# A two-layer encoder trunk with 32 experts: when the weights of the third expert pair, of the last pair and of the next gate are requested

**Profile.** One profiled execution on the slowest core, in us unless ns is written; L12 is line 12 of the kernel. 1 busy time (PEld: TensorE's weight loads), 2 busy tenths in 40 slices (PEclk: granted clock), 3 DMA queues, 4 the chain that ended last, 5 costly groups with the idle time before them and its releaser, 6 DMA issues.

```text
span 1416.6 us, 15433 instructions
## 1 busy us (share of the span) xinstructions
PE 1174.2 (83%) x5492; PEld 658.9 (47%) x5492; DVE 493.8 (35%) x997; ACT 347.6 (25%) x748; POOL 206.6 (15%) x273
## 2 busy tenths in 40 slices
PE   1998888998399877879959988889965997877896
PEld 1887555654333322224448875555543333222342
DVE  5235544723331211105252445454344211111243
ACT  4224444500011111113133334454010111111221
POOL 4002331010111111000020134201001111100001
PEclk8999999999599999999979998999976999999998
DMA  7101003041979999979000100033146999999701
GB/s 262 60 16 49 1 0 120 1 193 52 367 314 419 421 421 420 422 283 355 20 2 1 63 1 1 1 119 132 77 172 265 419 420 421 421 421 410 268 0 74
DMA packets 66763, 279.23 MB, mean 197 GB/s; under 512 B 16896, under 2 KB 17920, under 8 KB 41856
## 3 DMA queue, kind: packets, MB, share of 16 engines
q1 hardware_dynamic: 57472, 261.48, 46.0%
q0 software_dynamic: 9216, 16.80, 3.2%
HBM read 271.95 MB, written 23.07 MB: 208 GB/s over the span
## 4 chain that ended last, share of the span: by engine, by line
PE 63%; DMA 17%; DVE 8%; issue 4%; ACT 4%; SPq 3%; DVEq 0%; POOL 0%; ACTq 0%; POOLq 0%
DMA low<-in_w_up 13%; PE bank L1615 10%; PE bank L1569 8%; PE bank L1713 8%; PE bank L1377 7%; PE bank L1393 6%; PE bank L1632 4%; PE bank L1410 4%; PE bank L1421 3%; DMA high<-in_w_up 3%; PE bank L1700 2%; PE bank L1483 2%; PE bank L1491 2%; PE bank L1356 2%; ACT high L823 1%
## 5 line engine op out<-in xcount | busy, mean ns | idle before, releaser
L1713 PE MATMUL bank<-high,low 128*128 128x512 f32 x256 | 111.4, 593 | 3.0 <-DVE low L961 3.0
L1569 PE MATMUL bank<-low,high 128*128 128x512 f32 x256 | 112.9, 595 | 0.0
L1211 DVE TENSOR_TENSOR high<-high,bank 128x256 f32<-128x256 f32 x32 | 19.4, 605 | 264.4 <-ACT high L847 264.4
L944 DVE TENSOR_TENSOR w_lo<-low,w_hi 128x512 fp32r<-128x512 f32 (+1 forms) x80 | 56.2, 706 | 123.8 <-ACT w_hi L720 123.7
L1615 PE MATMUL bank<-low 128*64 128x512 f32 x384 | 88.3, 614 | 12.2 <-DMA low<-in_w_up 12.2
L1632 PE MATMUL bank<-low,high 128*64 128x512 f32 x352 | 80.4, 597 | 15.0 <-ACT high L849 15.0
L1615 PE MATMUL bank<-low,high 128*64 128x512 f32 x320 | 80.9, 663 | 14.2 <-DMA low<-in_w_up 14.2
L595 POOL TENSOR_TENSOR low<-low 128x128 f32<-128x128 f32 (+3 forms) x64 | 65.9, 1049 | 153.6 <-DVE low L1038 153.6
L1377 PE MATMUL bank<-w_hi,x_hi 128*128 128x336 f32 (+1 forms) x192 | 70.8, 369 | 18.3 <-DVE x_lo L980 10.2
L847 ACT ACTIVATE high<-bank 128x256 f32<-128x256 f32 x32 | 12.3, 384 | 296.0 <-PE bank L1615 296.0
L1713 PEld LDWEIGHTS bank<-high,low 128*128 128x128 f32 x256 | 48.0, 190 | 60.9 <-issue 57.4
(11 more groups left out here) (243 smaller groups left out, 1970.7 us busy)
## 6 DMA issues: line engine op xcount, KB each, us to landing
low<-in_w_gate SPq DMA_DIRECT2D x22, 2048.0 KB, 26.4
low<-in_w_up SPq DMA_DIRECT2D x22, 2048.0 KB, 31.5
low<-in_w_down SPq DMA_DIRECT2D x22, 2048.0 KB, 31.9
high<-in_w_gate SPq DMA_DIRECT2D x10, 2048.0 KB, 30.0
high<-in_w_up SPq DMA_DIRECT2D x10, 2048.0 KB, 35.6
high<-in_w_down SPq DMA_DIRECT2D x10, 2048.0 KB, 34.9
low<-in_w_in SPq DMA_DIRECT2D x6, 2048.0 KB, 13.8
low<-in_w_out SPq DMA_DIRECT2D x2, 4096.0 KB, 13.4
```

The source lines that it names most:

```text
L944: dve.tensor_tensor(unit_part(w_lo, k), unit_weights(k), unit_part(w_hi, k).bitcast(fp32), ALU.subtract).then_inc(lo_ready.sem, 1)
L1569: last = pe.matmul(ps(2 * (k % 2) + kind), oT[kind][:, m, t * P:(t + 1) * P], w_o[:, c, half * HALF:(half + 1) * HALF], start=(m == 0), st ...
L1713: last = pe.matmul(ps(6 + k % 2), xT[:, c, t * P:(t + 1) * P], w_g[:, c, cols], start=(c == 0), stop=(c == DC - 1))
```

**Starting point.**

| | before |
|---|---|
| time, median of 3 runs | 1412.34 us (1408.05 to 1417.85) |
| the profiled execution: its time | 1418.38 us |
| its span in the profile | 1416.6 us |
| TensorE matmul busy | 1174.2 us (83% of the span) |
| queue of hardware transfers | 261.48 MB, 46.0% of 16 engines' span |
| chain that ended last | TensorE 63%, DMA 17%, VectorE 8% |
| of it, transfers of w_up | 13% and 3% |
| loads of w_gate, w_up, w_down (low) | 2048 KB each, 26.4, 31.5, 31.9 us to landing |
| loads of w_pg | 2048 KB each, 19.7 us to landing |

**Reference program.**

```python
def hier_moe(x, w_rg, b_rg, w_re, b_re, w_gate, w_up, w_down):
    ...   # top-1 group, top-2 experts inside it, combine = their weights
    y = jnp.zeros_like(tf)
    for e in range(N_EXPERTS):
        hid = jax.nn.silu(t @ w_gate[e]) * (t @ w_up[e])
        y = y + combine[:, e:e + 1] * (hid @ w_down[e]).astype(jnp.float32)
    return y.astype(x.dtype).reshape(b, s, d)

for i in range(DEPTH):
    ...   # two kinds of attention
    h = h + mixed @ w_out[i]
    h = h + hier_moe(rmsnorm(h, g_moe[i]), w_rg[i], b_rg[i], w_re[i], b_re[i],
                     w_gate[i], w_up[i], w_down[i])
    gate = jax.nn.sigmoid((rmsnorm(h, g_ple[i]) @ w_pg[i]).astype(jnp.float32))
    h = h + (gate * (p[i] @ w_pe[i]).astype(jnp.float32)).astype(h.dtype)
return rmsnorm(h, g_final)
```

**Patch.** It does three things on the sync engine's queue. The loads of pair 2, the third pair, wait until the first two gathers of rows have landed. The gate and up weights of the last pair come as two parts, each with half of the eight chunks of both, and TensorE waits for each part ahead of its chunks. The two halves of the gate weights w_g are issued after the first and the second read-back, where they were issued ahead of all four, once the down matmuls of pair 14 were done.

```diff
-    gu_in = [Signal(f"gu_in{b}", 2 * 16 * uses[b]) for b in range(RING)]
+    gu_in = [Signal(f"gu_in{b}", 2 * 16 * (uses[b] - (b == (PAIRS - 1) % RING))) for b in range(RING)]
+    last_in = [Signal(f"last_in{k}", 2 * 16) for k in range(2)]
+    LAST = (PAIRS - 1) % RING
...
                 sp.wait_ge(wo_done.sem, wo_done.at(L, 2 * NT))
-                for n in range(1, RING):
-                    load_gate_up(n, n)
-                    load_down(n, n)
+                load_gate_up(1, 1)
+                load_down(1, 1)
+                for b in range(2):
+                    sp.wait_ge(x_got[b].sem, x_got[b].at(L, 16))
+                load_gate_up(2, 2)
+                load_down(2, 2)
...
-                for n in range(PAIRS // 6 * 6 + RING, PAIRS):
-                    sp.wait_ge(gu_done.sem, gu_done.at(L, n - RING + 1))
-                    load_gate_up(n, n % RING)
-                    sp.wait_ge(dn_done.sem, dn_done.at(L, n - RING + 1))
-                    load_down(n, n % RING)
+                sp.wait_ge(gu_done.sem, gu_done.at(L, PAIRS - RING))
+                for k in range(2):
+                    for j, of in enumerate((gate_v, up_v)):
+                        cols = slice(k * DC // 2 * DE, (k + 1) * DC // 2 * DE)
+                        to = slice((j * DC + k * DC // 2) * DE, (j * DC + (k + 1) * DC // 2) * DE)
+                        sp.dma_start(w_pair[LAST][:, :, to], of[L * PAIRS + PAIRS - 1][:, :, cols]).then_inc(last_in[k].sem, 16)
+                sp.wait_ge(dn_done.sem, dn_done.at(L, PAIRS - RING))
+                load_down(PAIRS - 1, LAST)
...
-                sp.wait_ge(dn_done.sem, dn_done.at(L, PAIRS - 1))
                 pg_v = io["w_pg"].rearrange("l (p c) n -> l p c n", c=DC)
-                for k in range(2):
-                    cols = slice(k * HALF, (k + 1) * HALF)
-                    sp.dma_start(w_g[:, :, cols], pg_v[L][:, :, cols]).then_inc(w_g_in[k].sem, 16)
...
                 for t in range(NT):
+                    if t:
+                        cols = slice((t - 1) * HALF, t * HALF)
+                        if t < 3:
+                            sp.dma_start(w_g[:, :, cols], pg_v[L][:, :, cols]).then_inc(w_g_in[t - 1].sem, 16)
                     if t == NT - 1:
                         sp.wait_ge(h_moe.sem, h_moe.at(L, 1))
                     sp.dma_start(back[t % 3], y_rows.rearrange("(a t p) d -> t p a d", a=2, p=P)[t]).then_inc(back_in[t].sem, 16)
...
-                def pair(n, nth, r, more):
+                def pair(n, nth, r, more, final=False):
...
-                    pe.wait_ge(gu_in[slot].sem, gu_in[slot].at(L, 32 * (nth + 1)))
+                    if not final:
+                        pe.wait_ge(gu_in[slot].sem, gu_in[slot].at(L, 32 * (nth + 1)))
                     for c in range(DC):
+                        if final and c % (DC // 2) == 0:
+                            part = last_in[c // (DC // 2)]
+                            pe.wait_ge(part.sem, part.at(L, 32))
...
-                    pair(n, n // RING, n % 6, n + 2 < PAIRS)
+                    pair(n, n // RING, n % 6, n + 2 < PAIRS, n == PAIRS - 1)
```

**Estimate beforehand.** The prediction took TensorE, then the stream of expert weights, to bound the expert stage. It summed 2 layers x (1.5 + 1.8) = 6.6 us, giving 1406 us, range 1398 to 1414.

**Effect.** Change in run time: -0.42%.

With the change the kernel takes 1410.03 us (median of 20 runs, 1401.45 to 1415.08). The kernel before took 1418.0 us (20 runs, 1408.05 to 1419.59) beside it. The ratio is 0.9958, with a 95% interval of 0.9939 to 0.9976: a small gain of 0.4%, about 6 us by the ratio and by the means (1415.7 and 1409.7 us), 8.0 us by the medians.

What follows compares the result with a forecast made beforehand.

Steps and rivals of the forecast that it cites:

- The start: Start of the expert stage: pair 2's loads held behind the gathers, net 0 to 3 us a layer, 1.5 likely.
- The split: End of the expert stage: last pair's gate and up weights in two parts, at most 1.8 us a layer.
- The gate move: After the last scatter: read-backs 3 to 5 us earlier, hidden by the embedding matmuls, gate weights in time; worth nothing.

**Why the prediction was right in its direction and wrong in its steps.**

**The main cause.** The change is 0.42% faster (interval 0.24% to 0.61%) because TensorE starts the last pair of a layer earlier: it no longer waits for all of that pair's gate and up weights, and the last pair but one, pair 14 (the count starts at 0), is done earlier. In the profiled executions the last pair starts 3.8 and 4.0 us earlier in the two layers, counted from the small matmuls ahead of the first gather. With the same transfers, but with TensorE waiting for both parts of the weights before the last pair, the ratio was 1.0005 (0.9976 to 1.0035): the gain was gone. No part did it alone: with only the two parts of the last load the ratio was 0.9997 (0.9971 to 1.0024), with only the later request of pair 2 it was 0.9987 (0.9964 to 1.001), with both 0.9974 (0.9952 to 0.9995).

**The time.** The prediction was 1406 us, a sum of 6.6 us taken from 1412.34 us; measured were 1410.03 us. As a share the sum is 0.47% against 0.42% measured. But the kernel before took 1418.0 us as the median of 20 runs, and against that 1406 us would have been 12 us where 8 us were measured. That the sum came near the share is luck, since its terms missed in both directions. The start was put at 1.5 us a layer and led by 0.4 and 1.2 us at pair 14. The split was put at 1.8 us, and the lead grew by 3.4 and 2.8 us from pair 14 to the last pair. The gate move was put at nothing, and the lead shrank by 0.4 and 0.2 us by the last gate matmuls.

**The start.** The prediction said that holding back pair 2's loads frees the first of the three slots near 393 us and makes the weight stream 2 us earlier, 1.5 us net a layer. The first half was right: the gather landed 4.4 us sooner and the slot's next load was issued at 393.29 us. The size of the second half was not. Pair 14 started 0.4 and 1.2 us earlier with the change and 0.5 and 0.8 us with this part alone, which measured 0.9987 (0.9964 to 1.001). The load of pair 2 went out only at 380.46 us, after a nearly idle stretch (45 GB/s from 370 to 380 us), and its 15 us and the next gathers filled the stretch that had been idle before. So from 368 to 402 us only 0.3 MB more had come in, worth 0.7 us at 420 GB/s. An earlier first pair moves little while the stream of weights is the bound.

**The split.** The prediction said that loading the last pair's gate and up weights in two parts saves at most the 1.82 us that TensorE waited for them, because TensorE was busy with pair 14 until 610.87 us. This step failed. The cap took pair 14's end as fixed, and with the change it came 1.7 us earlier: pair 14 waited 0.33 us instead of 3.22 us and took 7.09 us instead of 8.48 us, at a granted clock of 1.00 instead of 0.57 over 596 to 600 us. The split then passes this on, since there is no wait behind it. The two parts need each other: with pair 2's loads held back alone, pair 14 also ran in 7.09 us, and TensorE waited 3.18 and 2.63 us for the last weights; with the split alone the last pair came 2.0 and 1.0 us earlier, and no gain in time was measured.

**Why pair 14 ran at full clock** isn't settled. It took 7.09 us in 7 of 10 layers traced with pair 2's loads held back, and in 1 of 6 without. In all ten TensorE's first wait for weights came ahead of the seventh pair, in the other six ahead of the eighth, and from there a shorter and a longer wait mostly alternate. That puts pair 14, the fifteenth, at a shorter wait in the ten and at a longer one in the six. The order slipped in four layers, the same four in which pair 14 went the other way. This is the likely reason, but it was read from traces and not tested by itself.

**The gate weights.** The prediction called their move worth nothing, since the embedding matmuls would hide any change and the weights would land in time. Alone it measured 1.0012 (0.9991 to 1.0032), so in time that held. The mechanism was missed. The prediction took 640 us for the end of the read-backs, but the row it read is the first of four; VectorE took up the third at 652.50 us before, past the end of the embedding matmuls (648.6 us). The last scatter now landed in 2.98 us, the read-backs were issued 4.8 us behind it instead of 8.2 us, and then the third read-back stood behind 4 MB of gate weights and landed 19.11 us after its issue. ScalarE takes its squares before its first sigmoid, and TensorE waited 2.17 and 2.06 us for that. The prediction asked when the gate weights would be needed, and not who stood behind them. With the second half issued after the third read-back the wait was gone, the last gate matmuls started 2.2 and 2.0 us earlier, and the kernel took 0.9928 (0.9901 to 0.9954) of before; that interval overlaps the change's own, so the traces and not the times show this gain. The Trainium skill, "DMA: Bandwidth & Descriptors", section "Queues, rings and completion order", says that on each DMA engine the descriptors of one queue are consumed in ring order. This case's traces agree: the third read-back, 1 MB, landed 19.11 us after its issue behind those loads, and the first read-back of the same execution, of the same size and with none of them ahead of it, was in use 4.95 us after its issue.

**What to carry to other kernels.**

Cutting the last load into parts takes away the consumer's wait for it, but look at it together with what comes ahead. Here it brought no measured gain alone (0.9997), and its worth wasn't capped by the wait of one trace either: it let a saving ahead of it through that without it turned into a longer wait (3.18 us). An earlier start is worth little while a stream of transfers behind it is full. Before moving a load in a queue, list what will stand behind it and which engine, in its own order, waits for that: 2 MB put in front of one read-back cost 2 us a layer here.

**What the runs showed of the hardware.**

The same code took different times from run to run, by more than most of these effects. From the last gate group of layer 0 to the small matmuls ahead of the gather in layer 1, which no variant touches, the profiled executions took 376.4 us (before and the change), 371.4 us (with only the last load in two parts) and 370.1 us (with only the gate weights moved). The whole kernel before spread from 1408 to 1420 us. The granted clock differs with it: from the end of those gate matmuls on it was 0.92, 0.92, 0.93 and 0.94 in these four.

In the eight traced executions the same gate and up matmuls of a pair took 7.09 us after waits of up to 1.9 us and 8.4 to 10.1 us after waits of 3 us and more; after waits between 2.0 and 3.0 us they took 7.09 us twice and 8.55 to 8.78 us eleven times. In two of the long cases the granted clock in a window of 4 us near the start of the matmuls was 0.57 (before, pair 14, 596 to 600 us) and 0.60 (with only pair 2's loads held back, last pair, 612 to 616 us). So in this stage a long wait costs 1.3 to 3 us more than it lasts. The Trainium skill, "TensorE: Matmul & The Clock Gate", Part 1, calls the number of matmuls that run at half clock run-variable. The traces agree: with only the last load in two parts, pair 14 took 8.63 and 9.91 us in the two layers of one execution, after waits of 3.14 and 3.15 us.

With the change the last scatters of the two layers landed in 2.98 and 3.21 us; ahead of the first of them no transfer ran (0 GB/s from 622 to 623.7 us). The 32 scatters of that execution took 3.0 to 9.4 us, with a median of 8.1 us, and most were issued while the weight loads ran at 420 GB/s. The first gather landed in 3.80 us with pair 2's loads held back, and in 8.37 us behind them.
